# State space states updated per head: four multiply-and-adds of 64 columns in place of a product and a sum of 256

## The chip, the cores and the metric

One Trainium2 chip, all 8 cores. Each core computes one element of the batch of 8; the cores exchange nothing. The metric is the device time in microseconds of the slowest core.

## The reference

A layer with two branches, retention and Mamba-2 (state space), merged by gates. Cut to the state space branch, which the change touches:

```
def chunk_scan(q, k, v, log_a, s0, include_diag):
    # h_t = exp(a_t) h_{t-1} + k_t v_t^T, y_t = q_t h_t
    ...
    decay = exp(where(mask, acum_i - acum_j, -inf))
    y_intra = einsum('bcijgr,bcjgrp->bcigrp', scores[..., None] * decay, vc)
    def step(s, inp):
        y_inter = einsum('bign,bgrpn->bigrp', q_ch, s) * exp(a_ch)
        to_end = exp(a_ch[:, -1:] - a_ch)
        s_new = exp(a_ch[:, -1]) * s + einsum('bjgn,bjgrp->bgrpn', k_ch, to_end * v_ch)
        return s_new, y_inter

yc_f, sc_f = chunk_scan(context, s0=0, include_diag=True)           # forward
yl_f, _    = chunk_scan(latent,  s0=sc_f, include_diag=True)
# backward: the same on flipped sequences, include_diag=False
```

2048 latent and 256 context tokens, width 1024, 32 heads of 64 columns in 8 groups of 4 heads, state size 128. The state of one group is 128 x 256 (4 heads x 64 columns); each head has its own decay factor per chunk.

## The kernel before, in words

Five stages run one after the other with a join of all engines between them: `stage_h` (modulation and norm), `stage_r` (retention), `stage_p` (decays and step sizes), `stage_s` (state space branch) and `stage_o` (outputs). The change is in `stage_s`, which works with chunks of 128 tokens: 18 token tiles, 2 of context and 16 latent.

`stage_s` takes the groups g = 0 to 7 in laps. The lap variable G runs from -1 to 7. It has sixteen slots (c = 0 to 15), in which group G's outputs are made chunk by chunk while group G+1 is prepared, and then the backward phase of group G+1 (s = 0 to 16). The texts below call "lap g" the backward phase of group g and the sixteen slots behind it. The order of instructions on each engine is written out by hand in `on_pe`, `on_act`, `on_dve`, `on_pool` and `on_sp`; each engine runs its list in order and waits for semaphores (`wait_ge`), also for its own results.

In the slots:

- TensorE computes exponents (L1109, L1111), scores C B^T (`scores`, L1121), the product of C with the forward and backward state (`inter`, L1133, L1134), the outputs (`outputs`, L1158 to L1165), the projections of the next group (`project`, L1087, and `z_unit`, L1096, in every fourth slot), transposes, sums of squares (`squares`, L1141), and the increment of the forward state (`fwd_state`, L1192: X^T B into PSUM).
- ScalarE takes exponentials (`decays`, L1257), copies projections and transposes out of PSUM (`raw_copy`, L1270, `xb_copy`, L1312), applies SiLU to the convolution (`conv`, L1279, L1282) and to the gate (`z_silu`, L1289), and rounds the states to bf16 (`back_copy`, L1317, `fwd_copy`, L1326).
- VectorE computes the five convolution taps over 2308 columns (`tap`, L1378, L1381), the masked product (`masked`, L1391, tile `Ms`), the scaled inter-chunk term (`scaled_inter`, L1400, tile `gi`), the gated output (L1412), its scaling (L1419), and the forward state (`fwd_update`).
- GpSimd weights the inputs of the increments (`weighted`, L1522, tiles `xwb` and `xwf`) and issues the weights' DMAs.

In the backward phase TensorE makes one increment after the other (`back_state`, L1186) into two banks of PSUM in turn; increment s waits until the state sum s-2 has read its bank. At s = 8, 10, 11, 13 and 15 a projection of the group after next is put between. VectorE updates the backward state (`back_update`) into four tiles `Sb32` in turn, and ScalarE stores a bf16 copy of each. The forward states t = 0 to 3 are updated here too (after s = 2, 3, 4 and 7 of VectorE's list), the states t = 4 to 16 in the slots.

The PSUM banks 6 and 7 are shared in turn by projections, transposes, sums of squares and forward increments (the list `units`): a unit may start when the unit two before it has been read out. For a forward increment that is when its sum is done.

A state update is two VectorE instructions: the old state times the decay, which is broadcast over the 64 columns of each head, into a temporary (`Tb32` or `Tf32`), then the temporary plus the increment from PSUM into the new state. The product waits for the previous state's sum; the sum waits for the product, for TensorE's increment and for the bf16 copy of the state that is overwritten. The trace cuts the tile names: `s_Tb`, `s_Tf`, `s_Sb`, `s_Sf`.

Of the kernel before, what the change touches and what calls it, by code (L numbers as in the profile page):

```python
# [7 lines left out]
F32 = mybir.dt.float32  # L8
BF16 = mybir.dt.bfloat16
AF = mybir.ActivationFunctionType  # L10
ALU = mybir.AluOpType
# [12 lines left out]
class Counts:  # L24
# [24 lines left out]
    def step(self, name, *key):  # L49
        s, b = self.base(name)  # L50
        self.n[b] += 1
        self.seen[(name,) + key] = (name, self.n[b])
        return s, 1
# [21 lines left out]
def emit_program(table):  # L75
# [36 lines left out]
    with ExitStack() as st:  # L112
# [3 lines left out]
        def sb(name, shape, dt, stack=st):  # L116
            uid[0] += 1
            return stack.enter_context(nc.sbuf_tensor("s%d_%s" % (uid[0], name), list(shape), dt))
# [817 lines left out]
        def stage_s(ph):  # L936
# [7 lines left out]
            Sf_st = [sb("Sf_st%d" % i, [128, 256], BF16, ph) for i in range(2)]  # L944
            Sb32 = [sb("Sb32_%d" % i, [128, 256], F32, ph) for i in range(4)]
            Sf32 = [sb("Sf32_%d" % i, [128, 256], F32, ph) for i in range(2)]
            Tb32 = sb("Tb32", [128, 256], F32, ph)
            Tf32 = sb("Tf32", [128, 256], F32, ph)
            xwb = [sb("xwb%d" % i, [128, 256], BF16, ph) for i in range(4)]
            xwf = [sb("xwf%d" % i, [128, 256], BF16, ph) for i in range(2)]  # L950
            EL = sb("EL", [47, 2, 512], BF16, ph)
# [73 lines left out]
            def bbank(s):  # L1025

                return bank(5 - s % 2)
# [340 lines left out]
            def on_dve():  # L1368
# [49 lines left out]
                        dve.wait_ge(*ct.landed("ysd", n - 2))  # L1418
                    dve.tensor_tensor(out=ysT[n % 2][:], in0=e2[p % 2][:], in1=rb[p % 2][:].unsqueeze(1).broadcast_to([128, 2, 256]), op=ALU.mult).then_inc(*ct.step("fin", g, p))  # L1419

                def heads(tile):
                    return tile[:].rearrange("p (r q) -> p r q", q=64)

                def decay(g, s, d):
                    return ET[:, s, d, g * 4:(g + 1) * 4].unsqueeze(2).broadcast_to([128, 4, 64])

                def back_update(g, s):
                    if s == 0:
                        dve.wait_ge(*ct.at("bmm", g, 0))
                        if g > 0:  # L1430
                            dve.wait_ge(*ct.at("Scopy", g - 1, 16))
                        dve.tensor_copy(out=Sb32[0][:], in_=bbank(0)[:, 0:256]).then_inc(*ct.step("badd", g, 0))
                        return
                    dve.wait_ge(*ct.at("badd", g, s - 1))
                    dve.tensor_tensor(out=heads(Tb32), in0=heads(Sb32[(s - 1) % 4]), in1=decay(g, s, 1), op=ALU.mult).then_inc(*ct.step("bmul", g, s))  # L1435
                    if s >= 5:
                        dve.wait_ge(*ct.at("Scopy", g, s - 4))
                    dve.wait_ge(*ct.at("bmul", g, s))
                    dve.wait_ge(*ct.at("bmm", g, s))
                    dve.tensor_tensor(out=Sb32[s % 4][:], in0=Tb32[:], in1=bbank(s)[:, 0:256], op=ALU.add).then_inc(*ct.step("badd", g, s))  # L1440

                def fwd_update(g, t):
                    ps = ubank(("fs", g, t))[:, 0:256]
                    if t == 0:
                        dve.wait_ge(*ct.at("fmm", g, 0))
                        if g > 0:
                            dve.wait_ge(*ct.at("Sfc", g - 1, 15))
                        dve.tensor_copy(out=Sf32[0][:], in_=ps).then_inc(*ct.step("fadd", g, 0))
                        return
                    dve.wait_ge(*ct.at("fadd", g, t - 1))  # L1450
                    dve.tensor_tensor(out=heads(Tf32), in0=heads(Sf32[(t - 1) % 2]), in1=decay(g, t, 0), op=ALU.mult).then_inc(*ct.step("fmul", g, t))
                    if t >= 3:
                        dve.wait_ge(*ct.at("Sfc", g, t - 3))
                    dve.wait_ge(*ct.at("fmul", g, t))
                    dve.wait_ge(*ct.at("fmm", g, t))
                    dve.tensor_tensor(out=Sf32[t % 2][:], in0=Tf32[:], in1=ps, op=ALU.add).then_inc(*ct.step("fadd", g, t))

                for G in range(-1, 8):
                    for c in range(16):
# [394 lines left out]
```

## Time and profile before

| | |
|---|---|
| Median of 2 runs | 2487.56 us (2421.1 to 2554.02) |
| Profiled execution, its time | 2419.08 us |
| Span of its slowest core (core 7) | 2418.0 us |
| Spans of the eight cores | 2397.4 to 2418.0 us |
| TensorE busy | 1949.9 us (81%) |
| VectorE busy | 1396.1 us (58%) |
| ScalarE busy | 1069.4 us (44%) |
| GpSimd busy | 617.4 us (26%) |

The profile records one execution. Its span runs from the first to the last instruction of a core; the execution's own time is 1.1 us longer. Busy time counts an engine's instructions without waits, and instructions of one engine can overlap at their ends: the next one may start before the recorded end of the one before. So the time that an instruction occupies its engine is read from start to start, not from its length. In the timeline, each line has the start, the length, the engine and the line of code; in brackets stand the idle time before it and what ended it. PE is TensorE, DVE is VectorE, ACT ScalarE, POOL GpSimd.

### The profile page before, as it was taken

The page shows a single profiled execution, that of the slowest core. Times are in us where ns is not written, and L with a number is a line of the kernel's source. Part 1 is how long each engine was busy: PE and PEld are TensorE (multiplying, and loading weights), DVE is VectorE, ACT ScalarE, POOL GpSimd, SP SyncE. Part 2 cuts the span into 40 slices and gives each one's busy share as a digit, 9 for nine tenths or more (in the row PEclk, how much of TensorE's full clock was granted, in tenths as well). Part 3 has the DMA queues.
Part 4 walks back from the last instruction along what each step waited for, and adds up shares of the span by engine and source line. Part 5 has one row for each costly group of instructions (what it writes and reads, how often), then busy time and mean ns, then how long its engine had stood idle before and what let it go on. Part 6 is the DMA issues. An engine that isn't in the chain of part 4 may idle for free.

```text
span 2418.0 us, 37514 instructions; the slowest of 8 cores (2397.4 to 2418.0 us)
## 1 busy us (share of the span) xinstructions
PE 1949.9 (81%) x11496; PEld 984.4 (41%) x11496; DVE 1396.1 (58%) x1891; ACT 1069.4 (44%) x1886; POOL 617.4 (26%) x616
## 2 busy tenths in 40 slices
PE   7827998989988557968788787868687738999996
PEld 7713444444443423434334343434344313444442
DVE  0163455546555357988889787979888821111125
ACT  0122535445353345655656574656556532223223
POOL 0001233333333214232232323232322200002225
PEclk9858999999999778979899897979899769999999
DMA  5372203104010222111111111111110054463142
GB/s 144 124 158 66 31 19 57 22 19 61 23 27 23 40 49 22 18 24 19 21 24 23 24 23 22 20 24 23 21 21 14 12 138 139 101 177 90 39 165 113
DMA packets 161920, 131.84 MB, mean 55 GB/s; under 512 B 40210, under 2 KB 152850, under 8 KB 161299
## 3 DMA queue, kind: packets, MB, share of 16 engines
q1 hardware_dynamic: 93090, 97.86, 13.1%
q0 software_dynamic: 68640, 31.59, 11.1%
q8 instruction: 101, 1.65, 0.3%
q14 instruction: 89, 0.73, 0.1%
HBM read 134.27 MB, written 26.74 MB: 67 GB/s over the span
## 4 chain that ended last, share of the span: by engine, by line
PE 58%; DVE 13%; issue 11%; ACT 8%; DMA 4%; POOL 3%; SPq 1%; DVEq 1%; ACTq 0%; POOLq 0%
PE ps_all L1087 9%; PE ps_all L1646 8%; PE ps_all L379 6%; PE ps_all L368 4%; PE ps_all L1638 4%; PE ps_all L1111 3%; PE ps_all L195 3%; PE ps_all L1109 3%; DVE s_acc L1381 2%; PE ps_all L1096 2%; DMA s_wst<-w_ret_o 2%; DVE s_Ms L1391 2%; DVE s_Tb L1435 1%; PE ps_all L401 1%; PE ps_all L1657 1%
## 5 line engine op out<-in xcount | busy, mean ns | idle before, releaser
L1381 DVE SCALAR_TENSOR_TENSOR s_acc<-s_raw,s_vecs,s_acc 128x2308 f32<-128x2308 f32 (+1 forms) x128 | 331.9, 2593 | 5.7 <-DVE s_acc L1378 0.5
L1087 PE MATMUL ps_all<-s_hT,s_wxS 128*128 128x512 bf16 (+1 forms) x1216 | 287.6, 390 | 35.7 <-POOLq L129 17.1
L1522 POOL TENSOR_TENSOR s_xwf<-s_XB,s_wall 128x256 bf16<-128x256 bf16 x136 | 155.5, 1144 | 448.2 <-PE ps_all L1192 448.1
L379 PE MATMUL ps_all<-s_wR,s_hT 128*128 128x512 bf16 x1088 | 255.5, 386 | 12.1 <-ACT s_Gs L543 11.8
L1646 PE MATMUL ps_all<-s_yB,s_wo 128*128 128x512 bf16 x1024 | 234.1, 382 | 24.8 <-ACT s_wo L1671 24.8
L1087 PEld LDWEIGHTS ps_all<-s_hT,s_wxS 128*128 128x128 bf16 x1216 | 121.7, 105 | 165.4 <-issue 64.8
L1257 ACT ACTIVATE s_Dec<-ps_all 128x512 f32<-128x512 f32 x256 | 147.0, 596 | 77.2 <-PE ps_all L1111 72.4
L1522 POOL TENSOR_TENSOR s_xwb<-s_XB,s_wall 128x256 bf16<-128x256 bf16 x136 | 105.3, 786 | 228.8 <-ACT s_XB L1312 148.6
L1646 PEld LDWEIGHTS ps_all<-s_yB,s_wo 128*128 128x128 bf16 x1024 | 100.9, 99 | 148.9 <-issue 30.3
L379 PEld LDWEIGHTS ps_all<-s_wR,s_hT 128*128 128x128 bf16 x1088 | 105.7, 99 | 136.1 <-issue 27.3
L1391 DVE TENSOR_TENSOR s_Ms<-ps_all,s_Dec 128x1024 bf16<-128x1024 f32 x128 | 155.5, 1215 | 0.4 <-issue 0.4
L1638 PE MATMUL ps_all<-s_hT,s_wg 128*128 128x512 bf16 x512 | 125.7, 390 | 21.2 <-DMA s_wg<-w_in 11.1
L1270 ACT ACTIVATE s_raw<-ps_all 128x512 f32<-128x512 f32 (+1 forms) x152 | 85.2, 560 | 123.3 <-PE ps_all L1087 123.0
L589 ACT ACTIVATE s_yn<-ps_all,s_nmr,s_rstd 128x512 f32<-128x512 f32 x64 | 46.3, 773 | 196.3 <-DVE s_nmr L711 196.3
L1708 DVE TENSOR_TENSOR s_mT<-ps_all,s_sg 128x512 bf16<-128x512 f32 x32 | 22.0, 691 | 192.1 <-PE ps_all L1646 158.1
L1096 PE MATMUL ps_all<-s_hT,s_wzS 128*128 128x512 bf16 x512 | 126.7, 396 | 3.1 <-issue 1.2
L368 PE MATMUL ps_all<-s_hT,s_wR 128*128 128x512 bf16 x512 | 121.5, 387 | 5.8 <-ACT s_KT L534 5.8
L1684 ACT ACTIVATE s_sg<-ps_all 128x512 f32<-128x512 f32 x64 | 37.7, 592 | 192.6 <-PE ps_all L1638 192.5
L677 DVE COPY s_yT<-ps_all 128x512 bf16<-128x512 bf16 x64 | 27.2, 424 | 150.5 <-PE ps_all L467 150.5
L1400 DVE TENSOR_TENSOR s_gi<-ps_all,s_ecs 128x512 bf16<-128x512 f32 x128 | 87.4, 683 | 36.9 <-PE ps_all L1134 36.5
L1712 DVE TENSOR_TENSOR s_tm<-ps_all,s_sg 128x512 f32<-128x512 f32 x32 | 22.0, 691 | 148.4 <-PE ps_all L1646 137.0
L1109 PE MATMUL ps_all<-s_negm,s_identb 128*128 128x512 bf16 x256 | 103.3, 403 | 1.0 <-ACT s_Dec L1257 0.8
(210 smaller groups left out, 3868.7 us busy)
## 6 DMA issues: line engine op xcount, KB each, us to landing
s_wst<-w_mod SPq DMA_DIRECT2D x12, 1024.0 KB, 6.4
s_xt<-x SPq DMA_DIRECT2D x16, 512.0 KB, 4.8
s_wR<-w_in POOLq DMA_DIRECT2D x8, 1024.0 KB, 11.9
yrT_scr<-s_yT SPq DMA_DIRECT2D x32, 256.0 KB, 2.3
s_wxS<-w_in POOLq DMA_DIRECT2D x32, 256.0 KB, 4.6
ysT_scr<-s_ysT SPq DMA_DIRECT2D x64, 128.0 KB, 1.8
s_yB<-yrT_scr SPq DMA_DIRECT2D x4, 2048.0 KB, 16.3
s_wst<-w_ret_o SPq DMA_DIRECT2D x32, 256.0 KB, 3.1
```

The costliest lines, as they stand in the source:

```text
L368: ins = pe.matmul(ps, lhsT=wR["kq".index(kind)][:, kc, t * 128:(t + 1) * 128], rhs=hT[:, kc, 256 + b * 512:768 + b * 512], start=(kc == 0) ...
L379: ins = pe.matmul(ps, lhsT=hT[:, kc, tt * 128:(tt + 1) * 128], rhs=wR[2 if kind == "v" else 3][:, kc, :], start=(kc == 0), stop=(kc == 7))
L1087: ins = pe.matmul(ps[:, 0:w], lhsT=wx[k % 2][:, kc, :], rhs=hT[:, kc, t0:t0 + w], start=(kc == 0), stop=(kc == 7))
L1096: ins = pe.matmul(ps, lhsT=wz[:, kc, fc * 128:(fc + 1) * 128], rhs=hT[:, kc, 256 + blk * 512:768 + blk * 512], start=(kc == 0), stop=(kc = ...
L1109: pe.matmul(bank(d), lhsT=identb[:], rhs=negm[:, d, :], start=True, stop=False)
L1257: act.activation(out=Dec[c % 2][:, d, :], in_=bank(d), func=AF.Exp).then_inc(*ct.step("Dec", g, c, d))
L1381: dve.scalar_tensor_tensor(out=acc[:, u:2308], in0=raw[k % 2][:, u + kk:2308 + kk], scalar=wk, in1=acc[:, u:2308], op0=ALU.mult, op1=ALU.a ...
L1391: dve.tensor_tensor(out=Ms[c % 2][:].rearrange("p d r i -> p (d r) i"), in0=bank(4)[:, 0:128].unsqueeze(1).broadcast_to([128, 8, 128]), in ...
L1400: dve.tensor_tensor(out=gi[c % 2][:].rearrange("p d (r q) -> p d r q", q=64), in0=bank(5).rearrange("p (d r q) -> p d r q", d=2, r=4), in1 ...
L1522: return pool.tensor_tensor(out=out[:].rearrange("p (r q) -> p r q", q=64), in0=XB[g % 2][:, t, 0:256].rearrange("p (r q) -> p r q", q=64) ...
L1638: ins = pe.matmul(bank(2 + u % 2), lhsT=wg[n % 2][:, kc, f * 128:(f + 1) * 128], rhs=hT[:, kc, 256 + tb * 512:256 + (tb + 1) * 512], start ...
L1646: ins = pe.matmul(bank(u % 2), lhsT=wo[n % 2][:, kc, f * 128:(f + 1) * 128], rhs=yB[:, tb, kc, :], start=(kc == 0), stop=(kc == 15))
```

## The change

The product and the sum are replaced by four `scalar_tensor_tensor` instructions, one for each head of the group: 64 columns of the old state, times the head's decay (a column of 128 values, read through a pointer), plus 64 columns of the increment in PSUM, into 64 columns of the new state. All waits of a step now stand ahead of the first of the four, the one for TensorE's increment included; the last of the four raises the semaphore. The temporaries and the semaphore steps `bmul` and `fmul` are gone. The first state of each direction (a copy from PSUM) is as it was.

```diff
--- before.py
+++ after.py
@@ -944,8 +944,6 @@
             Sf_st = [sb("Sf_st%d" % i, [128, 256], BF16, ph) for i in range(2)]
             Sb32 = [sb("Sb32_%d" % i, [128, 256], F32, ph) for i in range(4)]
             Sf32 = [sb("Sf32_%d" % i, [128, 256], F32, ph) for i in range(2)]
-            Tb32 = sb("Tb32", [128, 256], F32, ph)
-            Tf32 = sb("Tf32", [128, 256], F32, ph)
             xwb = [sb("xwb%d" % i, [128, 256], BF16, ph) for i in range(4)]
             xwf = [sb("xwf%d" % i, [128, 256], BF16, ph) for i in range(2)]
             EL = sb("EL", [47, 2, 512], BF16, ph)
@@ -1418,11 +1416,13 @@
                         dve.wait_ge(*ct.landed("ysd", n - 2))
                     dve.tensor_tensor(out=ysT[n % 2][:], in0=e2[p % 2][:], in1=rb[p % 2][:].unsqueeze(1).broadcast_to([128, 2, 256]), op=ALU.mult).then_inc(*ct.step("fin", g, p))
 
-                def heads(tile):
-                    return tile[:].rearrange("p (r q) -> p r q", q=64)
-
-                def decay(g, s, d):
-                    return ET[:, s, d, g * 4:(g + 1) * 4].unsqueeze(2).broadcast_to([128, 4, 64])
+                def step(out, old, new, g, s, d):
+
+                    for r in range(4):
+                        h = g * 4 + r
+                        ins = dve.scalar_tensor_tensor(out=out[:, r * 64:(r + 1) * 64], in0=old[:, r * 64:(r + 1) * 64], scalar=ET[:, s, d, h:h + 1],
+                                                       in1=new[:, r * 64:(r + 1) * 64], op0=ALU.mult, op1=ALU.add)
+                    return ins
 
                 def back_update(g, s):
                     if s == 0:
@@ -1432,12 +1432,10 @@
                         dve.tensor_copy(out=Sb32[0][:], in_=bbank(0)[:, 0:256]).then_inc(*ct.step("badd", g, 0))
                         return
                     dve.wait_ge(*ct.at("badd", g, s - 1))
-                    dve.tensor_tensor(out=heads(Tb32), in0=heads(Sb32[(s - 1) % 4]), in1=decay(g, s, 1), op=ALU.mult).then_inc(*ct.step("bmul", g, s))
                     if s >= 5:
                         dve.wait_ge(*ct.at("Scopy", g, s - 4))
-                    dve.wait_ge(*ct.at("bmul", g, s))
                     dve.wait_ge(*ct.at("bmm", g, s))
-                    dve.tensor_tensor(out=Sb32[s % 4][:], in0=Tb32[:], in1=bbank(s)[:, 0:256], op=ALU.add).then_inc(*ct.step("badd", g, s))
+                    step(Sb32[s % 4], Sb32[(s - 1) % 4], bbank(s), g, s, 1).then_inc(*ct.step("badd", g, s))
 
                 def fwd_update(g, t):
                     ps = ubank(("fs", g, t))[:, 0:256]
@@ -1448,12 +1446,10 @@
                         dve.tensor_copy(out=Sf32[0][:], in_=ps).then_inc(*ct.step("fadd", g, 0))
                         return
                     dve.wait_ge(*ct.at("fadd", g, t - 1))
-                    dve.tensor_tensor(out=heads(Tf32), in0=heads(Sf32[(t - 1) % 2]), in1=decay(g, t, 0), op=ALU.mult).then_inc(*ct.step("fmul", g, t))
                     if t >= 3:
                         dve.wait_ge(*ct.at("Sfc", g, t - 3))
-                    dve.wait_ge(*ct.at("fmul", g, t))
                     dve.wait_ge(*ct.at("fmm", g, t))
-                    dve.tensor_tensor(out=Sf32[t % 2][:], in0=Tf32[:], in1=ps, op=ALU.add).then_inc(*ct.step("fadd", g, t))
+                    step(Sf32[t % 2], Sf32[(t - 1) % 2], ps, g, t, 0).then_inc(*ct.step("fadd", g, t))
 
                 for G in range(-1, 8):
                     for c in range(16):
```

## Rows read from the trace of the kernel before

**Rows 1.** Busy time by stretch (us; then each engine, granted clock, DMA).
```profile
936.00:1950.00 1014.00, 812.65 (x5752) 397.99 (x5749) 869.25 (x1052) 602.88 (x1043) 301.06 (x323) 0.88 0.14 21
1601.00:1633.00 32.00, 20.06 (x71) 7.62 (x69) 19.93 (x44) 17.28 (x34) 12.90 (x20) 0.68 0.17 26
1633.00:1735.00 102.00, 89.15 (x686) 45.81 (x686) 94.13 (x92) 62.57 (x104) 26.50 (x23) 0.95 0.15 21
1869.00:1897.00 28.00, 10.41 (x31) 3.00 (x31) 21.61 (x45) 15.71 (x30) 12.19 (x20) 0.54 0.04 10
```

**Rows 2.** First copy of each lap, line 1432: length, first and last start.
```profile
L1432 DVE COPY s_Sb<-ps_all x8: 406/408/411, 936.4 to 1869.2; 128x256 f32<-128x256 f32 x8
```

**Rows 3.** VectorE's groups: busy us, mean ns | idle before, releaser.
```profile
L1391 DVE TENSOR_TENSOR s_Ms<-ps_all,s_Dec 128x1024 bf16<-128x1024 f32 x128 | 155.5, 1215 | 0.4 <-issue 0.4
...
L1451 DVE TENSOR_TENSOR s_Tf<-s_Sf,s_ET 128x256 f32<-128x256 f32 x128 | 81.1, 634 | 0.0
...
L1435 DVE TENSOR_TENSOR s_Tb<-s_Sb,s_ET 128x256 f32<-128x256 f32 x128 | 64.3, 502 | 9.2 <-DVE s_Sb L1440 0.9
L1440 DVE TENSOR_TENSOR s_Sb<-s_Tb,ps_all 128x256 f32<-128x256 f32 x128 | 53.9, 421 | 67.4 <-PE ps_all L1186 54.6 <-DVE s_Tb L1435 12.8
L1456 DVE TENSOR_TENSOR s_Sf<-s_Tf,ps_all 128x256 f32<-128x256 f32 x128 | 53.9, 421 | 23.5 <-DVE s_Tf L1451 20.9 <-PE ps_all L1192 2.5
```

**Rows 4.** Timeline in the slots: start us, us, engine, instruction, [idle before].
```profile
1661.56 0.41 DVE L1451 TENSOR_TENSOR s_Tf<-s_Sf,s_ET 128x256 f32<-128x256 f32 x1
...
1666.66 1.04 POOL L1522 TENSOR_TENSOR s_xwf<-s_XB,s_wall 128x256 bf16<-128x256 bf16 x1 [4.09 <-PE ps_all L1192]
...
1667.15 0.84 DVE L1451 TENSOR_TENSOR s_Tf<-s_Sf,s_ET 128x256 f32<-128x256 f32 x1
...
1668.16 0.42 DVE L1456 TENSOR_TENSOR s_Sf<-s_Tf,ps_all 128x256 f32<-128x256 f32 x1 [0.17 <-DVE s_Tf L1451]
...
1668.49 1.22 DVE L1391 TENSOR_TENSOR s_Ms<-ps_all,s_Dec 128x1024 bf16<-128x1024 f32 x1
```

**Rows 5.** Timeline of VectorE, three backward operations in a row.
```profile
1612.49 0.42 DVE L1435 TENSOR_TENSOR s_Tb<-s_Sb,s_ET 128x256 f32<-128x256 f32 x1
1613.09 0.42 DVE L1440 TENSOR_TENSOR s_Sb<-s_Tb,ps_all 128x256 f32<-128x256 f32 x1 [0.17 <-PE ps_all L1186]
1613.61 0.44 DVE L1435 TENSOR_TENSOR s_Tb<-s_Sb,s_ET 128x256 f32<-128x256 f32 x1
```

**Rows 6.** Waits between 930 and 1945 us: total us, times, longest.
```profile
DVE s_Sb L1440 <- PE ps_all L1186: 54.6, 54, 2.7
PE ps_all L1186 <- DVE s_Sb L1440: 46.6, 35, 2.4
...
DVE s_gi L1400 <- PE ps_all L1134: 36.5, 34, 1.5
...
PE ps_all L1121 <- DVE s_Ms L1391: 24.0, 25, 1.9
```

**Rows 7.** Timeline of VectorE in earlier stages, instructions with pointer scalars.
```profile
120.06 2.11 DVE L254 TENSOR_SCALAR s_hT<-ps_all,s_sc,s_shf 128x128 bf16<-128x128 bf16 x8 [1.27 <-PE ps_all L207]
...
271.61 1.27 DVE L639 SCALAR_TENSOR_TENSOR s_S32r<-s_S32r,s_g,ps_all 128x1024 f32<-128x1024 f32 x1
272.80 1.28 DVE L627 SCALAR_TENSOR_TENSOR s_rt<-ps_all,s_ropet 128x512 f32<-128x512 f32 x2
```

**Rows 8.** Timeline: a backward phase, then two waits in the slots.
```profile
1605.57 0.42 DVE L1440 TENSOR_TENSOR s_Sb<-s_Tb,ps_all 128x256 f32<-128x256 f32 x1 [1.94 <-PE ps_all L1186]
...
1615.34 0.42 DVE L1456 TENSOR_TENSOR s_Sf<-s_Tf,ps_all 128x256 f32<-128x256 f32 x1 [0.17 <-DVE s_Tf L1451]
...
1616.02 1.86 PE L1087 MATMUL ps_all<-s_hT,s_wxS 128*128 128x256 bf16 x8 [1.44 <-DVE s_Sf L1456]
...
1657.27 0.22 PE L1121 MATMUL ps_all<-s_CT,s_BT 128*128 128x128 bf16 x1 [0.50 <-DVE s_Ms L1391]
...
1711.92 0.22 PE L1121 MATMUL ps_all<-s_CT,s_BT 128*128 128x128 bf16 x1 [1.54 <-DVE s_Ms L1391]
```

## The prediction

> **What bounds the kernel now.** The shares of busy time of the whole span average over five stages, so I begin with the table of busy time by stretch. All the changed instructions lie in the stretch 936 to 1950 us (the laps of the state space stage), where VectorE is busy for 869 of 1014 us and TensorE for 813 [rows 1]. One lap takes 133.3 us: the first of the eight copies that open a lap starts at 936.4, the last at 1869.2, seven laps later [rows 2]. A lap has two parts that behave differently. In the first 32 us (the backward phase) neither engine is full: 20 us each, and TensorE's granted clock is 0.68. In the next 102 us (the sixteen slots) VectorE shows 94 us and TensorE 89 [rows 1]. There both nearly bind, and this decides the case: what VectorE saves in the slots is worth only what TensorE waits for VectorE. The view of waits gives that: over all laps the score matmul waits 24.0 us for VectorE's masked product (25 times), the state matmul of the backward phase 46.6 us for the state add, and against that VectorE waits 54.6 us for that matmul and 36.5 us for the inter-chunk matmul [rows 6].
>
> **The old step.** There are 128 forward and 128 backward steps, each a product and a sum [rows 3]. In the slots an undisturbed product takes 0.41 us. Beside a GpSimd product, which then runs for 1.04 us, it takes 0.84 us [rows 4]. The mean of the forward product is 634 ns, of the backward one 502 ns [rows 3]. Then comes a gap of 0.17 us, in which the sum waits for the product's semaphore, and the sum, 420 ns. An instruction that waits for nothing starts 0.33 to 0.34 us after the sum's start (1668.16 to 1668.49 [rows 4]). So a forward step occupies VectorE for 0.63 + 0.17 + 0.34 = 1.14 us, a backward one for 1.01 us. Where the next step depends on this one (backward steps in a row), its product starts 0.10 us after the sum's end, and the period is 1.12 us (1612.49 to 1613.61 [rows 5]).
>
> **The new step.** Four multiply-and-adds of 64 columns: state from SBUF, scalar by pointer from SBUF, increment from PSUM. This form does not stand in the trace at 64 columns, but it does at 1024: start 271.61, next instruction at 272.80, so 1.19 us [rows 7]. A column costs 1.04 ns (sums and masked products of 256 and 1024 columns take 420 or 421 and 1215 ns, 795 ns for 768 columns [rows 3]), 1024 of them 1.06 us. The fixed part is then 0.12 to 0.13 us from start to start, and the recorded length is 1.27 us, 0.21 over the columns. At 64 columns: 0.067 + 0.125 = 0.19 us from start to start, 0.28 us for the recorded length. The eight 128-column instructions in 2.11 us support it: about 0.25 us each, 0.12 over their columns, also with pointer scalars from PSUM [rows 7]. Nothing waits between the four, and they touch different columns. So a step occupies VectorE for 4 x 0.19 = 0.76 us; its result is complete 3 x 0.19 + 0.28 = 0.85 us after its start; dependent steps follow each other every 0.95 us. Bounds: 0.14 us each if a pointer scalar cost nothing more here (the 256-column sum's 0.07 us over its columns), so 0.54 us; 0.28 us each if they did not overlap at all, so 1.12 us. I take 0.19, the row of the same form. The new instruction reads only one tensor from SBUF, and neither the sum nor any other row of rows 3 and 4 with a PSUM input is lengthened beside GpSimd; so I let the 0.84 us case vanish as well.
>
> By the Trainium skill (Perfetto Trace Analysis, Optimizing Scalar/DVE Operations) a Vector instruction has a fixed cost of about 60 ns with SBUF and about 125 ns with PSUM, and on a saturated engine one should group into larger operations. That speaks against this change: an estimate from that page is 4 x 192 = 767 ns against 327 + 392 = 719 ns. By it alone the 256 steps would cost 12 us more, 2431 us, where my rows give VectorE 81 us back. The trace agrees with the 125 ns for pointer-scalar instructions [rows 7], but the plain sum shows only about 70 ns [rows 4].
>
> In all VectorE gets back 128 x (1.14 - 0.76) + 128 x (1.01 - 0.76) = 49 + 32 = 81 us. What of it lies on the path:
>
> **Slots of laps 0 to 6.** A block of four slots ends in a score matmul that waits for the masked product. In the lap from 1633 us the waits I find are 0.50 us at 1657.27 and 1.54 us at 1711.92 [rows 8]; between them one block end with a wait too short to be listed (I put 0.2). Between these points TensorE hangs on its own work and on ScalarE's copies, so a block gains no more than its wait. VectorE saves four steps per block, 1.0 to 1.5 us. Gains: 0.5, 0.2, 1.4, and in the last block (two steps; there VectorE alone decides until the last convolution tap) 0.8. Together 2.9 us a lap, x 7 = 20 us, of 7 x 13 x 0.38 = 35 us that VectorE saves there. The other 15 us come back as a longer wait of the inter-chunk product for TensorE (36.5 us now [rows 6]).
>
> **Backward phase of laps 0 to 6.** From the sum at 1605.57 to the projection at 1616.02, which waits 1.44 us for a forward sum [rows 8], VectorE goes through the rest of one step, a copy (0.34) and eight steps, four of them beside GpSimd. That forward sum ends at 1615.76 [rows 8], 10.2 us after the start. New: one whole step 0.76, the copy 0.34, and of the eight steps five with something independent behind them at 0.76, two with a dependent step behind them at 0.95, and the last one to its end, 0.85: 0.76 + 0.34 + 3.80 + 1.90 + 0.85 = 7.65 us, so 2.5 us earlier. The first step loses: its product formerly ran in the 1.94 us for which the sum waited for TensorE [rows 8]; now all of it comes after the matmul, 0.42 us more; this is in the sum. Behind it on VectorE stand the forward copy and the next step. Then TensorE sets the pace with projections, and the same loss (54 backward sums wait for TensorE [rows 6]) is hidden, since the next matmul waits for the sum two steps back, and a projection lies between. The last four steps are again one behind the other, less the 0.42 us of the step behind the last projection: 0.3 us. Together 2.8 us, x 7 = 20 us. The clock: I let it fall and rise as before.
>
> **Lap 7.** Its backward phase (1869 to 1897) has no projections, and VectorE shows 21.6 us of 28 [rows 1]. It gains the 2.5 us, and nine dependent steps x 0.17 = 1.5 us: 4 us. Its slots have no convolution; VectorE is busy for most of them, thirteen steps x 0.17 to 0.6 us, of which I count 3 us.
>
> Removing the two tiles and the product's semaphore moves nothing else; no DMA or queue is touched. GpSimd's products get shorter, but GpSimd waits far longer than it works, so this is worth nothing.
>
> **Sum.** 20 + 20 + 4 + 3 = 47 us off the profiled execution's 2419.1 us: 2372 us. The median of the two runs shown is 2487.6 (2421.1 and 2554.0), 68 us above the profiled execution; the sum does not describe that difference, and my number is to be read beside 2419 and 2421. A measurement of this kernel tells about 2%, 48 us, from no change, so the forecast stands just at that edge.
>
> **Rivals.**
> (a) *All of VectorE's saving arrives*, because TensorE's waits for ScalarE shrink too (ScalarE's convolution and copies wait for VectorE). Against it: blocks in which TensorE never waits. It gives 2419 - 75 = 2344 us. Chance 0.15.
> (b) *TensorE takes over in the slots at once.* The slots give 5 instead of 23 us, the backward phases their 24: 2390 us; with a step of 0.9 us, 2405. For it: 89 of 102 us busy and few waits. Chance 0.22.
> (c) *Slower: late matmuls.* The new step can't begin before its matmul. If the four instructions do not overlap (0.28 us each), a step takes 1.12 us, nothing is saved by the mean, and each of the 54 backward sums that wait for TensorE, and some ten forward ones, ends 1.12 - 0.42 = 0.7 us later instead of 0.42. If half of these 64 reach the path that is +22 us: 2441 us. It decides from about 1.05 us a step. Against it: [rows 7]. Chance 0.07.
> (d) *Only the number and width of instructions counts* (gap and lengthened product would have cost nothing). Without them the old step is 2 x 0.335 = 0.67 us, the new 0.76: +0.09 x 256 = +23 us, 2442 us. Against it stand the 0.17 us gaps and the 0.84 us rows. Chance 0.03. This is the outcome of the page's advice on grouping named above.
>
> **How the numbers follow.** The forecast has 0.53, with its own range 2355 to 2390. For eight times in ten I take 2345 to 2412, which holds (a), (b) and the forecast, and leaves out (c) and (d). Faster by over 2% (under 2370): half of the forecast's chance and (a), 0.41. Slower by over 2% (over 2467): (c) with all 64 late sums on the path (+45 us) and something on top, which I give most of its chance, 0.05; within 2%: 0.54.
>
> **What would show it.** In the profile after: instructions of 64 columns with about 280 ns each, starting 0.19 us apart; no lengthening beside GpSimd; laps of about 127.6 us instead of 133.3; backward phases about 29 us long; the waits of the score matmul for the masked product nearly gone, and the inter-chunk product's wait for TensorE up from 36.5 to some 50 us. I am wrong if the spacing is over 0.25 us, if VectorE saves its 81 us and the laps do not shrink (b), or if the clock in the backward phase takes another course than 0.68.

## The result

The changed kernel takes 2401.4 us (median of 11 runs), the kernel before 2422.0 us (10 runs): ratio 0.992, 95% interval 0.991 to 0.994. That is 19 us less, under 1%, where I forecast 47 us. Ratios and their intervals leave out executions in which the cores of one die ran slower; the traces of e1 and e8 below come from such executions.

The profiled execution after took 2408.1 us. First the stretches of core 0 by busy time (the columns of [rows 1]): the whole stage, then the sixth lap's backward phase and its slots.

```profile
936.00:1951.00 1015.00, 837.01 (x5752) 406.35 (x5750) 843.28 (x1565) 602.70 (x1044) 283.77 (x325) 0.86 0.14 21
1582.30:1610.40 28.10, 18.53 (x67) 6.96 (x66) 18.23 (x71) 15.49 (x30) 14.24 (x21) 0.70 0.18 26
1610.40:1715.30 104.90, 91.64 (x687) 46.74 (x687) 92.69 (x129) 63.96 (x107) 22.08 (x22) 0.92 0.15 22
```

VectorE is busy for 26 us less than in [rows 1] (869 to 843). TensorE, with the same 5752 instructions, is busy for 24 us more (813 to 837), at a granted clock of 0.86 instead of 0.88. (That table was of core 7.) Core 0 is one of two in which the last lap went badly, see below. On core 1, which is not, VectorE's busy time falls by 34 us (868 to 834) and TensorE's hardly changes (812 to 815). The 81 us of the forecast are not all busy time: 20.9 and 12.8 us of them were the sums' waits for the products [rows 3], which stand as idle time in this table.

The copy that opens each lap, and the new groups of VectorE (columns of [rows 3]):

```profile
L1432 DVE COPY s_Sb<-ps_all x8: 406/408/411, 936.5 to 1851.3; 128x256 f32<-128x256 f32 x8
```
```profile
L1389 DVE TENSOR_TENSOR s_Ms<-ps_all,s_Dec 128x1024 bf16<-128x1024 f32 x128 | 155.7, 1217 | 0.5 <-PE ps_all L1119 0.4
L1423 DVE SCALAR_TENSOR_TENSOR s_Sb<-s_Sb,s_ET,ps_all 128x64 f32<-128x64 f32 x512 | 109.2, 275 | 77.4 <-PE ps_all L1184 66.1 <-DVE s_Sb L1423 8.7 <-DVE s_Sb L1432 1.7
L1423 DVE SCALAR_TENSOR_TENSOR s_Sf<-s_Sf,s_ET,ps_all 128x64 f32<-128x64 f32 x512 | 109.1, 275 | 34.4 <-PE ps_all L1190 34.1
```

A lap takes 130.7 us (914.8 / 7) on this core, against 133.3 [rows 2] and the forecast 127.6. One instruction takes 275 ns where I forecast 280. The waits, between 930 and 1950 us on core 0:

```profile
ACT s_raw L1268 <- PE ps_all L1085: 124.6, 85, 2.9
...
DVE s_Sb L1423 <- PE ps_all L1184: 66.1, 43, 2.8
DVE s_gi L1398 <- PE ps_all L1132: 43.6, 45, 1.9
DVE s_Sf L1423 <- PE ps_all L1190: 34.1, 52, 1.8
PE ps_all L1184 <- DVE s_Sb L1423: 30.3, 35, 1.3
...
PE ps_all L1119 <- DVE s_Ms L1389: 11.0, 25, 0.6
```

Against [rows 6], TensorE waits less for VectorE (the score matmul 24.0 to 11.0, the state matmul 46.6 to 30.3), and VectorE waits more for TensorE: for the forward increment 34.1 us (2.5 for the old sum [rows 3]), for the backward one 66.1 (54.6), for the inter-chunk matmul 43.6 (36.5, and some 50 forecast). On core 1 the waits for the forward increment and for the inter-chunk matmul are smaller, 26.8 and 38.3 us, since core 0's contain its bad last lap. VectorE's saved time is there; much of it has become waiting for TensorE.

**Where the time went, by part of the lap.** On each core I measured from the opening copy to the lap's first masked product (backward phase) and from there to the next copy (slots; in lap 7, to the start of the last masked product), and took the mean of the 8 cores of the one profiled execution of each kernel:

| us | backward, laps 0-6 | slots, laps 0-6 | backward, lap 7 | slots, lap 7 |
|---|---|---|---|---|
| before | 30.05 | 103.25 | 25.6 | 50.5 |
| after | 27.82 | 102.67 | 23.6 | 52.7 |
| difference in all | 7 x 2.23 = 15.6 less | 7 x 0.58 = 4.1 less | 2.0 less | 2.2 more |
| forecast | 20 less | 20 less | 4 less | 3 less |

The sum is 19.5 us, close to the timed 19 us of the slowest core. The backward phases gave most of what I said; the slots gave a fifth.

**The last lap.** Windows of busy time in lap 7, core 0 first and then core 1 (PEclk is the third figure from the end, as in the header):

```profile
core 0: us, PE busy (x) PEld busy (x) DVE busy (x) ACT busy (x) POOL busy (x), PEclk, DMA share, GB/s
...
1875.00:1890.00 15.00, 14.25 (x89) 6.64 (x90) 9.69 (x17) 5.42 (x11) 1.22 (x2) 0.50 0.02 4
1890.00:1920.00 30.00, 28.61 (x177) 13.00 (x175) 19.87 (x42) 13.11 (x27) 3.67 (x6) 0.50 0.04 12
```
```profile
1875.00:1890.00 15.00, 14.01 (x143) 7.29 (x141) 14.66 (x33) 9.70 (x22) 3.27 (x5) 1.00 0.04 11
1890.00:1920.00 30.00, 21.97 (x245) 12.24 (x244) 26.02 (x53) 17.95 (x38) 2.87 (x6) 0.98 0.11 30
```

On core 0 the clock stays at 0.50 (1.2 GHz) for these first 45 us of lap 7's slots while TensorE is busy in 42.9 of them, and for 9 us more behind them; core 1 does the same work at 2.4 GHz. These slots took 64.2 us on cores 0 and 7 and 47.7 to 51.5 on the others (mean 48.9); before they took 49.4 to 53.1 on all. In the timed runs this costs little: the slowest core lies 12.5 us above the middle one, against 10 us before.

**How a step looks.** Timeline of VectorE on core 0 in the sixth lap's backward phase:

```profile
1589.57 0.86 DVE L1423 SCALAR_TENSOR_TENSOR s_Sb<-s_Sb,s_ET,ps_all 128x64 f32<-128x64 f32 x4 [2.37 <-PE ps_all L1184]
...
1591.44 0.85 DVE L1423 SCALAR_TENSOR_TENSOR s_Sf<-s_Sf,s_ET,ps_all 128x64 f32<-128x64 f32 x4
1592.20 0.85 DVE L1423 SCALAR_TENSOR_TENSOR s_Sb<-s_Sb,s_ET,ps_all 128x64 f32<-128x64 f32 x4
...
1593.74 0.85 DVE L1423 SCALAR_TENSOR_TENSOR s_Sb<-s_Sb,s_ET,ps_all 128x64 f32<-128x64 f32 x4
1594.83 0.86 DVE L1423 SCALAR_TENSOR_TENSOR s_Sb<-s_Sb,s_ET,ps_all 128x64 f32<-128x64 f32 x4 [0.24 <-DVE s_Sb L1423]
1595.92 0.85 DVE L1423 SCALAR_TENSOR_TENSOR s_Sb<-s_Sb,s_ET,ps_all 128x64 f32<-128x64 f32 x4 [0.24 <-DVE s_Sb L1423]
1596.70 0.85 DVE L1423 SCALAR_TENSOR_TENSOR s_Sf<-s_Sf,s_ET,ps_all 128x64 f32<-128x64 f32 x4
```

Four instructions end 0.85 us after the first starts, and an independent follower starts after 0.76 us (1591.44 to 1592.20): both as forecast. A dependent follower starts after 1.09 us (1593.74 to 1594.83), not after 0.95; the old pair took 1.12 [rows 5]. So backward steps in a row gain almost nothing. The step at 1589.57 had to wait 2.37 us for its increment, and all of it lies behind that wait; before, the product ran ahead and only the sum followed [rows 8].

Now the slots of the same lap, VectorE and then TensorE:

```profile
1623.30 0.86 DVE L1423 SCALAR_TENSOR_TENSOR s_Sf<-s_Sf,s_ET,ps_all 128x64 f32<-128x64 f32 x4 [1.29 <-PE ps_all L1190]
...
1643.06 0.69 DVE L1398 TENSOR_TENSOR s_gi<-ps_all,s_ecs 128x512 bf16<-128x512 f32 x1 [1.50 <-PE ps_all L1132]
...
1649.46 0.85 DVE L1423 SCALAR_TENSOR_TENSOR s_Sf<-s_Sf,s_ET,ps_all 128x64 f32<-128x64 f32 x4
...
1662.35 0.86 DVE L1423 SCALAR_TENSOR_TENSOR s_Sf<-s_Sf,s_ET,ps_all 128x64 f32<-128x64 f32 x4 [1.24 <-PE ps_all L1190]
...
1690.27 0.85 DVE L1423 SCALAR_TENSOR_TENSOR s_Sf<-s_Sf,s_ET,ps_all 128x64 f32<-128x64 f32 x4 [1.82 <-PE ps_all L1190]
```
```profile
1639.38 0.22 PE L1119 MATMUL ps_all<-s_CT,s_BT 128*128 128x128 bf16 x1 [0.35 <-DVE s_Ms L1389]
...
1647.87 0.38 PE L1139 MATMUL ps_all<-s_sqb,s_onesb 128*128 128x256 bf16 x2 [0.61 <-ACT s_raw L1268]
...
1667.02 0.22 PE L1119 MATMUL ps_all<-s_CT,s_BT 128*128 128x128 bf16 x1 [0.46 <-DVE s_Ms L1389]
```

In three of the steps shown VectorE now waits 1.2 to 1.8 us for the increment, and TensorE's waits in these rows are 0.35 to 0.61 us. The step at 1649.46 runs beside a GpSimd product (1648.98 to 1650.02) and is not lengthened. That part of the forecast holds: the old product took 0.84 us in that place [rows 4].

### The profile page after: what moved, and what is told of

Same layout as the page of the kernel before. It is cut to its first block, busy times and chain, and to the rows that moved or that the text cites. A ratio compares the mean times of both kernels' runs of the same rounds, so it can differ in the third digit from the quotient of the medians.

```text
span 2407.1 us, 37770 instructions; the slowest of 8 cores (2371.6 to 2407.1 us)
## 1 busy us (share of the span) xinstructions
PE 1972.1 (82%) x11496; PEld 993.4 (41%) x11496; DVE 1369.7 (57%) x2403; ACT 1068.2 (44%) x1886; POOL 598.3 (25%) x616
## 4 chain that ended last, share of the span: by engine, by line
PE 59%; DVE 13%; issue 10%; ACT 8%; DMA 3%; POOL 3%; POOLq 2%; SPq 1%; DVEq 1%; ACTq 0%
PE ps_all L1085 10%; PE ps_all L1642 9%; PE ps_all L379 6%; PE ps_all L1634 4%; PE ps_all L368 4%; PE ps_all L1109 3%; PE ps_all L1107 3%; PE ps_all L195 3%; DVE s_Sb L1423 2%; DVE s_acc L1379 2%; POOLq L129 2%; PE ps_all L1094 2%; DVE s_Ms L1389 2%; DMA s_wst<-w_ret_o 2%; PE ps_all L401 1%
## 5 line engine op out<-in xcount | busy, mean ns | idle before, releaser
L1518 POOL TENSOR_TENSOR s_xwf<-s_XB,s_wall 128x256 bf16<-128x256 bf16 x136 | 141.2, 1039 | 478.1 <-PE ps_all L1190 477.9
L1423 DVE SCALAR_TENSOR_TENSOR s_Sb<-s_Sb,s_ET,ps_all 128x64 f32<-128x64 f32 x512 | 109.2, 275 | 77.4 <-PE ps_all L1184 66.1
L1634 PE MATMUL ps_all<-s_hT,s_wg 128*128 128x512 bf16 x512 | 123.7, 386 | 19.6 <-DMA s_wg<-w_in 12.7
L1423 DVE SCALAR_TENSOR_TENSOR s_Sf<-s_Sf,s_ET,ps_all 128x64 f32<-128x64 f32 x512 | 109.1, 275 | 34.4 <-PE ps_all L1190 34.1
L1398 DVE TENSOR_TENSOR s_gi<-ps_all,s_ecs 128x512 bf16<-128x512 f32 x128 | 87.6, 685 | 43.8 <-PE ps_all L1132 43.6
```

The source lines that it names most:

```text
L1398: dve.tensor_tensor(out=gi[c % 2][:].rearrange("p d (r q) -> p d r q", q=64), in0=bank(5).rearrange("p (d r q) -> p d r q", d=2, r=4), in1 ...
L1423: ins = dve.scalar_tensor_tensor(out=out[:, r * 64:(r + 1) * 64], in0=old[:, r * 64:(r + 1) * 64], scalar=ET[:, s, d, h:h + 1], in1=new[:, ...
L1518: return pool.tensor_tensor(out=out[:].rearrange("p (r q) -> p r q", q=64), in0=XB[g % 2][:, t, 0:256].rearrange("p (r q) -> p r q", q=64) ...
L1634: ins = pe.matmul(bank(2 + u % 2), lhsT=wg[n % 2][:, kc, f * 128:(f + 1) * 128], rhs=hT[:, kc, 256 + tb * 512:256 + (tb + 1) * 512], start ...
```

## The experiments

All were timed in five rounds, with the kernel before on the same chip; ratios are to it. "After" in what follows is 0.992.

**e1_bwd and e2_fwd: one half of the change each.**

```
e1:  back_update(g, s): one wait for bmm, then step(...)     fwd_update as before
e2:  fwd_update(g, t):  one wait for fmm, then step(...)     back_update as before
```

> Only the backward steps are four multiply-and-adds, the forward steps stay product and sum. Theory A (the slots are paced by TensorE and ScalarE, the gain of the change lies in the backward phases): most of the change's 19 us is here, 8 to 15 us faster than before (ratio 0.994 to 0.997), the first seven backward phases shorter by 1.2 to 1.8 us each, the slots as before within 0.3 us a lap. Theory B (VectorE still sets the slots' pace, and what it saves there is lost in waits for the forward increment): the same for this kernel, since it leaves the slots alone.

> Only the forward steps are four multiply-and-adds. Theory A: 4 to 10 us faster than before (ratio 0.996 to 0.998), half of it from the three forward steps inside each backward phase (about 0.8 us a lap), and the slots shorter by 0.6 us a lap at most, though VectorE has 0.38 us less work in each of 13 steps. Theory B: also a small gain, but with idle time of VectorE ahead of the forward steps of 30 us in total, and that idle time, not TensorE's work, is what ends last in the slots.

Ratios 0.995 (0.993 to 0.997) and 0.993 (0.990 to 0.995): 13 and 18 us, where both together gave 19. e1's time came as expected; e2 gave 18 us where 4 to 10 were expected. In the backward phases of laps 0 to 6 e1 saves 1.9 us a lap, e2 1.7 (three forward steps run there too), both 2.2. In the slots e1 saves none, e2 0.6 a lap. I had expected only 0.8 of e2 in the backward phases. What either half saves alone, both save little more of together: VectorE's work there is only part of the path.

**e3_early_wait: the kernel before, whose product also waits for the increment.** This takes from the old form only the running ahead.

```
   dve.wait_ge(*ct.at("fadd", g, t - 1))
+  dve.wait_ge(*ct.at("fmm", g, t))        # and "bmm" in back_update
   dve.tensor_tensor(out=heads(Tf32), ...)
```

> The kernel before with one thing changed: the product also waits for TensorE's increment, so that it can't run ahead of it any more. This is the wait that the change moved, without the new instructions. Theory A: the loss stays in the backward phases, at most 0.6 us a lap, and in the slots under 0.3 us a lap: 0 to 6 us slower (ratio 1.000 to 1.0025). Theory B: each of some 50 forward steps loses 0.4 to 0.8 us on VectorE, which sets the pace: 20 us or more slower (ratio 1.008 and up).

Ratio 1.012 (1.010 to 1.014): 28 us slower, 1.9 us a lap in the slots and 1.0 in the backward phases. That is theory B's range, 20 us or more. The forecast had priced this wait at one late step in a lap and called the rest hidden. In the trace VectorE now waits with the product where it waited with the sum:

```profile
DVE s_Tb L1436 <- PE ps_all L1186: 49.2, 36, 2.6
...
DVE s_Tf L1453 <- PE ps_all L1192: 13.7, 35, 1.2
```

In the old form a late step then ends 0.42 + 0.17 + 0.42 = 1.0 us behind its increment instead of 0.42; in the new form it is 0.85. So a late step loses more in e3 than in the change. But the changed kernel has more of them (on core 0, 52 forward and 43 backward waits against 35 and 36), so the 28 us show that the running ahead mattered, and do not measure what its loss costs the change.

**e4_one_head: less of VectorE's work in the changed kernel.** The slots' forward steps update one head of four (three heads' forward states stay as they are from t = 4 on).

```
-  step(Sf32[t % 2], Sf32[(t - 1) % 2], ps, g, t, 0)
+  step(Sf32[t % 2], Sf32[(t - 1) % 2], ps, g, t, 0, 4 if t < 4 else 1)
```

> The changed kernel, but in the slots (forward states 4 to 16) only the first of the four heads is updated; the other three heads' forward states are left as they were. VectorE has 0.57 us less to do in each of 13 steps a lap, 52 us over seven laps, and the waits and their order stay. Theory A: VectorE's time in the slots is worth little: at most 7 us faster than the changed kernel (ratio to before 0.989 to 0.993), and VectorE waits longer for TensorE. Theory B: VectorE sets the pace, 25 to 50 us faster than the changed kernel (ratio to before 0.972 to 0.982).

Ratio 0.987 (0.985 to 0.989). 13 steps x 3 x 0.19 = 7.4 us a lap less work on VectorE shorten the slots by 2.1 us (102.67 to 100.58): 0.28 us for each. Neither theory's range holds it. A step of one head also ends 0.57 us sooner behind a late increment, which is more than VectorE's work taken away. So 0.28 is an upper bound for the worth of that work alone.

**e5_late_step: the forward step behind the next slot's masked product and inter-chunk product**, so that VectorE need not wait for a late increment.

```
-  if G >= 0 and c < 13 and j < 3:
-      fwd_update(G, c + 4)
+  if 1 <= c <= 13:                 # behind masked, scaled_inter
+      fwd_update(G, c + 3)
```

> The changed kernel with each forward step of the slots moved on VectorE: behind the masked product and the scaled inter-chunk term of the following slot, so that the increment has landed. The run with the early wait alone cost 28 us (ratio 1.012), so neither first theory held whole. Theory C (the changed kernel loses in the slots because each forward step stands on VectorE ahead of its increment and holds up the masked product behind it): VectorE's wait for the increment, 34 us in total, falls under 10 us, and the slots get 1 to 2 us a lap shorter: 7 to 14 us faster than the changed kernel (ratio to before 0.986 to 0.989). Theory A (TensorE and ScalarE set the slots' pace): no gain over the changed kernel beyond 3 us, or a loss, since the bank of the increment comes free later.

Ratio 1.003 (1.001 to 1.005), so 26 us worse than the change: theory C fails. VectorE's wait for the increment went from 34 to 13 us, but the state is then late for ScalarE's copy and the inter-chunk matmul:

```profile
ACT s_Sf_st L1324 <- DVE s_Sf L1423: 102.1, 83, 2.6
...
DVE s_gi L1398 <- PE ps_all L1132: 66.0, 66, 2.0
...
DVE s_Sf L1423 <- PE ps_all L1190: 12.8, 21, 1.1
```

**e6_early_inc: the forward increment's matmul ahead of the slot's projections.**

```
   new = slot_units(G + 1, c)
+  fwd_state(G, c + 4)              # was behind projections, squares and scores
   for u in new: project(u) ...
```

> The changed kernel with the forward increment's matmul moved on TensorE: directly behind the slot's outputs, ahead of the slot's projections, so that it lands 3 to 4 us earlier; VectorE's list is as it was. Theory C: VectorE's wait for the increment falls from 34 us to under 10 us and the slots get 1 to 2 us a lap shorter, 7 to 14 us faster than the changed kernel (ratio to before 0.986 to 0.989). Theory A: within 3 us of the changed kernel, or slower, since the projection behind it now waits for VectorE to read the increment's bank.

Ratio 1.086 (1.081 to 1.090); the slots take 135 us. The increment shares two PSUM banks in turn with the projections, and holds its bank until VectorE comes to the step:

```profile
PE ps_all L1085 <- DVE s_Sf L1423: 108.2, 49, 5.6
...
PE ps_all L1175 <- DVE s_Sf L1423: 55.0, 24, 3.9
```

Theory C fails here too. The order around the step is no free choice: neither the step later nor the increment earlier pays.

**e7_fill and e8_before_fill: does idleness cost the clock?** Matmuls into an unused bank in the backward phases, in the changed kernel and in the one before.

```
+  fill(4)                          # identity by mask into bank 2
   for s in range(17):
       if s >= 2:
           back_state(g, s)
+          if s <= 7 or g == 7: fill(1)
```

> The changed kernel with matmuls whose result nobody reads, in TensorE's idle time of the backward phases: four of 512 columns ahead of the third increment, one behind each increment up to the seventh, and in the last lap one behind each. Theory D (a good part of the expected gain is lost to the granted clock: 0.5 for 102 us of the first seven laps' slots against 82 before, and on two cores for 54 us of the last lap's slots): the stretch at 0.5 behind the backward phases gets shorter, the last lap's slots never take 64 us, the slowest core comes within 15 us of the median core, and the kernel is 8 us or more faster than the changed one (ratio to before 0.989 or lower). Rival: the clock falls all the same and the fillers only delay increments, 0 to 10 us slower than the changed kernel.

> The kernel before with the same fillers. Theory D: the change's worth with the clock held alike (this run against the one with fillers and the change) is larger than 19 us, 25 to 35 us; the fillers alone bring the kernel before 0 to 8 us. Rival: the fillers do to both the same, and the difference stays at 19 us.

Ratios 0.991 (0.987 to 0.994) and 0.999 (0.997 to 1.000). The time at half clock in the backward phases of laps 0 to 6 falls a little in the changed kernel (109 to 93 us), its time does not. The two differ by 0.008, 19 us, as the kernels without fillers do, so the rival's case holds and theory D's does not. But the fillers did not hold the clock: in e7, lap 7's slots were at 0.50 for 54 us on three cores, where the change had two. What the clock itself costs is therefore not measured by this pair.

**e9_mixed: the old form where the increment is late, the new one elsewhere.**

```
   late = t in (4, 6, 10, 14)       # backward: s in (2, 9, 10, 11, 12)
+  if late: product; wait for fmm; sum
+  else:    wait for fmm; step(...)
```

> The changed kernel, but the old form (the product first, the sum behind it once the increment is there) in those steps before which the trace after shows VectorE waiting for the increment: in the slots the forward steps t = 4, 6, 10 and 14 (0.57, 0.52, 1.22 and 0.76 us of waiting), in the backward phases the steps s = 2, 9, 10, 11 and 12 (1.1 to 2.4 us each; in the last lap s = 2 and 10). Nothing else differs. Theory A (the forecast is missed because the product can no longer run ahead of an increment that is late, and only there): a late step ends 0.85 us after its increment in the new form and about 0.45 us after it in the old, so some 0.4 us for each of 9 steps in 7 laps, 25 us if all of it is on the path, and 10 us at least; ratio to the kernel before 0.981 to 0.988. Theory B (the gain is missed because TensorE's work sets the laps, whatever the form of the step): as the changed kernel, 0.990 to 0.995. Theory C (the length of the old form beside GpSimd weighs more than the late start): slower than the changed kernel, 0.995 to 1.0.

Ratio 0.990 (0.988 to 0.993), which the timing does not separate from the change; theory A's 0.981 to 0.988 is missed, and theory B's 0.990 to 0.995 holds it. The trace shows the mechanism at work and too small: backward phases 26.85 (0.97 less a lap), slots 101.89 (0.78 less), together 7 x 1.75 = 12 us; lap 7 gives 0.9 us more in its backward phase and loses 1.3 in its slots, where three cores show 35 us and more at half clock. The 12 us are those of one execution; 0.990 against 0.992 is 5 us, with intervals that leave room for none and for 12. Of the versions that leave nothing out it is the fastest by the trace, by an amount that the timing cannot tell.

**e10_more_pe and e11_before_more_pe: 6.0 us a lap more of TensorE's work in the slots**, after and before.

```
+  if c >= 2:
+      pe.matmul(bank(d), lhsT=identb[:], rhs=negm[:, d, :], start=True, stop=True)
   pe.matmul(bank(d), lhsT=identb[:], rhs=negm[:, d, :], start=True, stop=False)
```

> The changed kernel with each mask matmul of the slots issued twice (128x512, the first overwritten by the second; 28 more in a lap in the slots, at 0.21 us each at the full clock 6.0 us a lap, 0.42 us each at the half). The output is the same. Theory B (TensorE's work sets the slots since the steps are shorter): the whole added time arrives, 6 us a lap and more at the half clock, 45 to 60 us in all, ratio 1.010 to 1.017. Theory A (the slots are set by a chain through VectorE, ScalarE and TensorE with idle time on each): less than half of it arrives, 0 to 22 us, ratio 0.992 to 1.001.

> The kernel before the change with each mask matmul of the slots issued twice, the same 6.0 us a lap of added TensorE work that cost the changed kernel 4.0 us a lap in the slots (102.67 to 106.63) and 0.4 per cent against before. The output is the same. Theory B (in the kernel before, VectorE's work set the slots and covered TensorE's; in the changed kernel TensorE's sets them): clearly less than 4.0 us a lap arrives here, 1 to 2.5 us, ratio 1.003 to 1.009, and the changed kernel's lead shrinks when TensorE's work grows. Theory A (the same chain sets the slots in both): 4.0 us a lap here too, ratio 1.011 to 1.014.

e10: ratio 1.003 (1.002 to 1.005); the slots go from 102.67 to 106.63, 4.0 us of 6.0. e11: ratio 1.011 (1.003 to 1.019), the slots from 103.25 to 106.12, 2.9 of 6.0. By the slots both lie between their theories; by the ratio e11 fits theory A, but its interval is wide. TensorE's work counts for 0.66 in the changed kernel and 0.48 before, and with this load on both, the change gains nothing in the slots (106.1 before, 106.6 after). That fits a cover of TensorE's work by VectorE's that was partial before and is thinner now. The clock differs too: in the slots e10 shows 11.3 us a lap at half clock where the change shows 13.5, so its 0.66 is rather too low. On core 0 VectorE's waits for TensorE rise in e10 to

```profile
DVE s_gi L1400 <- PE ps_all L1134: 54.8, 37, 2.0
DVE s_Sf L1425 <- PE ps_all L1192: 39.7, 50, 2.2
```

**e12_less_pe: the changed kernel with seven of eight matmuls in the slots' projections** (one eighth of the hidden channels is left out for the gate and three of four channel blocks).

```
-  for kc in range(8):
+  for kc in range(7):              # laps 0 to 6, z_unit and project with k > 0
```

> The changed kernel with one of the eight matmuls left out of each projection in the slots of laps 0 to 6 (22 a lap, about 5.2 us a lap less TensorE work at the full clock; it leaves out one eighth of the hidden channels for the gate and for three of the four blocks of channels). Theory B (TensorE's work sets the slots of the changed kernel): 3 us a lap and more arrives, 21 to 40 us, ratio 0.975 to 0.984. Theory A (a chain in which VectorE's and ScalarE's turns weigh as much): less than 1.5 us a lap, ratio 0.988 to 0.992.

Ratio 0.987 (0.977 to 0.996, a wide interval). The slots fall from 102.67 to 99.88: 2.8 of 5.2 us, 0.54 for each, just short of theory B's 3. (At the full clock the 22 matmuls are nearer to 4.5 us: 20 of 512 columns at 0.21 us and two of 256 at 0.11. Then it is 0.62 for each.) Per microsecond taken away, TensorE's work is worth at least about twice VectorE's (0.28 at most, e4).

**The clock in the slots, over all traces.** For each lap and core I set the slots' length against the time that the record shows at 0.50 within them, and fitted a line through the 56 laps of a kernel:

| kernel | form of the forward step | us of slots per us at half clock |
|---|---|---|
| before, e1, e3, e8, e11 | old | 0.09, 0.11, 0.10, 0.19, 0.14 |
| after, e2, e4, e5, e6, e7, e10 | new | 0.29, 0.28, 0.28, 0.22, 0.24, 0.20, 0.21 |
| e9 (mixed), e12 (less TensorE) | mixed, new | 0.19, 0.13 |

Without a fit: laps with 9 to 12.5 us at half clock took 103.0 us before (35 of them) and 101.9 after (17), those between 12.5 and 16 us 103.8 (15) and 102.5 (10), those with 16 us and more 103.1 (5) and 103.7 (24), and the one and the five with under 8.5 us 102.8 and 100.6. I read this as VectorE's longer work having hidden TensorE's slow stretches, which now show. It is a correlation within kernels. The slopes are uncertain by 0.02 to 0.04, e8's by 0.09 (its cores 0 to 3 alone give 0.10), and with e8 at 0.19 the two rows all but touch; the slope is smaller when TensorE has less to do (e12). That the change makes the slow stretches longer is not shown: they take 13.5 us a lap in the slots after and 11.7 before, but 14.1 in e1 and e3, with the old forward form, and 12.7 and 12.0 in e2 and e4, with the new one.

## Why the prediction was off

The sign was right and the size wrong: 19 us where 47 were forecast. The 2401 us lie outside the forecast's own range of 2355 to 2390 and inside the wide one of 2345 to 2412. By its steps:

**The new step: right.** 0.19 us apart, 0.85 us to the end, 0.76 us of VectorE, no lengthening beside GpSimd. The Trainium skill (Perfetto Trace Analysis, Optimizing Scalar/DVE Operations) gives a fixed cost of about 125 ns for a Vector instruction with PSUM; the spacing of 0.19 us less 0.067 us for 64 columns agrees. By my estimate from that page alone the 256 steps would have become 12 us longer; the kernel became 19 us faster. With it falls rival (d), in which the gaps and the lengthened products had cost nothing.

**The dependent period: mis-sized**, 1.09 instead of 0.95 us. Nine such steps in lap 7 are 1.3 of the 2 us missing there. In the sixth lap's first part the way from the first late step to the end of the forward sum took 10.19 us (1605.57 to 1615.76 [rows 8]) and now 7.98 (1589.57 to 1597.55): 2.2 saved for 2.5 forecast, and the two dependent steps in it are the 0.3. Over laps 0 to 6 these two make 2 us.

**"The same loss is hidden": failed.** I charged the late start once in a lap. e3 shows that, with the old form, waiting first costs 28 us in all; e9's trace shows that giving the five backward and four forward late steps their old form back is worth 1.75 us a lap, 12 us (the timing, 5 us, does not separate this from nothing). The matmul two steps on is not all that waits: the next step, the copies of ScalarE and, in the slots, the inter-chunk matmul stand behind the step as well (e5 shows these last two).

**The slots, 20 us and 3 in lap 7: the step that failed most**, 4.1 us less and 2.2 more. I read the gain off TensorE's waits for the masked product. Those waits did shrink (24.0 to 11.0 us in all, so 13 us and not nearly all), but a wait that disappears at a block's end isn't the lap's gain when TensorE has the same work to do. I had counted 2.9 us a lap for 4.9 us of VectorE's work (13 x 0.38), 0.59 for each; e4 puts it at 0.28 at most, and the change, which also starts its steps late, got 0.12. Rival (b), "TensorE takes over in the slots at once", with 5 us for all slots, comes closest to the 1.9 us measured. TensorE's work weighs more than VectorE's in the changed kernel (e10 and e12 against e4: 0.66 and 0.54 against 0.28 at most), and VectorE waits for the increment (2.5 us before, 34.1 after, 26.8 on core 1). But TensorE's work already counted for 0.48 before (e11) and VectorE's still counts for something (e4): the two share the pace, and neither simply takes over.

**"The clock: I let it fall and rise as before": failed.** In the backward phase it did (0.70 for 0.68 in the sixth lap). In the slots of laps 0 to 6 a us at half clock went with 0.1 us more before and with 0.3 after, a correlation. In lap 7 two cores of the profiled execution ran 54 us of slots at 1.2 GHz. That a faster VectorE causes these stretches isn't shown: e7 and e8 put work into the idle parts ahead of them, and the stretches stayed.

**The backward phases, 20 us: nearly right by luck.** 15.6 came. I worked from one lap, and one that gained much: in the mean of the cores the sixth lap's takes 28.2 us for 31.3 before, the third's 28.5 for 28.5. And the late starts (0.97 us a lap by e9) and the dependent steps (0.3) together come to 9 us, where only 4.4 are missing; so the rest of this sum was too low.

So of the 27.5 us missing, these parts can be named: late starts about 12 (in both phases, by e9's trace; 5 by its timing), dependent steps 3, and 5 in lap 7's slots, of which some 4 are the two cores at half clock (without them the mean is 48.9 us, 1.7 less than before). What is left is some 7 us by these figures, and more by e9's timing. It lies in the slots of laps 0 to 6, where 16 us are missing and e9 gives back 5.5. An estimate from e4 and e9 fits it: 4.9 us of VectorE's work at 0.28 are 1.4 us a lap, less 0.8 for the late starts is 0.6, and 0.58 was measured. Both terms are loose, the first an upper bound and each from one execution. How TensorE's pace and its clock share in making VectorE's work worth so little stays open: no kernel here held the clock fixed.

## What to carry to other kernels

Fusing a product and a sum into one operation takes away the half that could run ahead of a late operand: count the waits that end on that operand, not only the mean time of the operations. The difference at each of them is the most it can cost: here 63 late steps at 0.4 us are 25 us, and e9's trace gave back 12. Where two engines are both busy for 87 to 92% of a stretch, work taken from one is worth a fraction: here at most 0.28 on VectorE and 0.54 to 0.66 on TensorE. Whether shortening both pays more, no run here shows. An order around a step that shares buffers is priced by who holds the buffer: an earlier matmul made the changed kernel 9% slower (1.086 against 0.992).

## What the runs showed that I had not expected

A semaphore from the last of four 64-column instructions releases a dependent one 0.24 us after the record's end, 0.52 us after that instruction's start (1593.74 + 3 x 0.19 to 1594.83); from a 256-column sum it was 0.10 us after the end, 0.52 after the start [rows 5]. Splitting does not shorten the last piece's way to its reader. And TensorE's granted clock was at 0.50 for 54 us of lap 7's slots, with TensorE busy for 42.9 of the first 45, on two of eight cores that run the same program. The stretch began some 3 us after the lap's opening copy and lasted 75 us in all; before, the one at this place lasted 27 to 38 us on every core. It was as long on three cores in e7 and on one in e2, so a run's slowest core can hang on it.
